# Routed experts: down products in PSUM banks 5 and 6, first rows in and last rows out through TensorE transposes

### Which function is being tuned?

```python
def expert_choice_ffn(h, w_router, wg, wu, wd):      # 16 experts; h: (1024, 1024) latent, (128, 1024) context
    cap = EC_FACTOR * N // N_EXPERTS                 # 128 latent rows, 16 context rows per expert
    aff = jax.nn.softmax((h @ w_router).astype(jnp.float32), axis=-1)
    gate, idx = lax.top_k(aff.T, cap)
    xs = h[idx]
    hid = jax.nn.silu(jnp.einsum("ecd,edf->ecf", xs, wg)) * jnp.einsum("ecd,edf->ecf", xs, wu)
    out = jnp.einsum("ecf,efd->ecd", hid, wd) * gate[..., None].astype(h.dtype)
    return jnp.zeros_like(h).at[idx.reshape(-1)].add(out.reshape(-1, D))
...
    xs = xs + g2s * fs.reshape(Bs, Ls, D_MODEL)      # h is the modulated RMS norm of xs
```

### What does the change do?

Three things change in each expert phase. Down products go to banks 5 and 6, and step f waits for the products of two steps before instead of f = 0 and 1 waiting for the last down eviction. The first expert's rows come in by one indirect DMA of whole 4 KB rows; VectorE scales them, TensorE transposes them into banks 0 and 1 (after the context products), and ScalarE and VectorE evict four blocks each with the modulation. The last expert's down results are transposed by TensorE into banks 2 and 7, the first six blocks between the down products, and VectorE and ScalarE write half of the gated rows each, which go out by one indirect DMA of whole rows. The whole-row indices and factors come from four more small products for the first and last expert.

```diff
@@ -386,6 +387,8 @@
         gate = yT[:, 1764:1772].rearrange("p (b g) -> p b g", b=2)
         scale = yT[:, 1756:1764].rearrange("p (b g) -> p b g", b=2)
         idx = yT[:, 1776:1784].bitcast(U32).rearrange("p (b g) -> p b g", b=2)
+        found_whole = yT[:, 1784:1787]
+        idx_whole = yT[:, 1788:1789].bitcast(U32)
         lower = yT[:, 1792:1920]
         iota = yT[:, 1920:2048]
         outT = yT[:, 3456:4480].rearrange("p (k c) -> p k c", k=8)
@@ -745,15 +748,17 @@
                 def scaled(e):
 
                     b = e % 2
-                    pool.wait_ge(*at(m + f"xs{b}", 64 * (e // 2 + 1)))
+                    pool.wait_ge(*at(m + f"xs{b}", 64 * (e // 2 + b)))
                     four = xs[b].rearrange("p (g c) -> p g c", g=4)
                     nc.gpsimd.tensor_tensor(four, four, scale[:, b, :].rearrange("p (g o) -> p g o", o=1).to_broadcast([P, 4, 256]),
                                             ALU.mult).then_inc(s(m + "xsc"), 1)
 
                 broadcast(1)
-                pool.wait_ge(*at(m + "idx", 1))
-                gather(0)
-                scaled(0)
+                pool.wait_ge(*at(m + "whole", 1))
+                pool.sem_inc(s("e.pool_turn"), 1)
+                pool.indirect_dma_start(
+                    out=xs[0], out_offset=None, in_=xg_d,
+                    in_offset=bass.IndirectOffsetOnAxis(ap=idx_whole, axis=0)).then_inc(s(m + "first"), 16)
                 for e in range(NE):
                     if e + 2 < NE:
                         pool.wait_ge(*at(m + "ranked", e + 1))
@@ -763,6 +768,15 @@
                         gather((e + 1) % 2)
                         scaled(e + 1)
                     pool.wait_ge(*at(m + "rows", e + 1))
+                    if e + 1 == NE:
+                        pool.wait_ge(*at(m + "lrows", 1))
+                        pool.sem_inc(s("e.pool_turn"), 1)
+                        pool.indirect_dma_start(
+                            out=xd, out_offset=bass.IndirectOffsetOnAxis(ap=idx_whole, axis=0),
+                            in_=orow[e % 2], in_offset=None, compute_op=ALU.add).then_inc(s(m + "added"), 16)
+                        pool.wait_ge(*at(m + "added", 64 * e + 16))
+                        pool.sem_inc(s(m + "scattered"), 1)
+                        continue
                     for g in range(4):
                         pool.sem_inc(s("e.pool_turn"), 1)
                         pool.indirect_dma_start(
@@ -1345,6 +1359,10 @@
                 def find_columns(e):
 
                     pe.wait_ge(*at(m + "frev", e + 1))
+                    if e in (0, NE - 1):
+                        for g in range(4):
+                            mm(ps[32 * g:32 * g + 32, 7, 256:259], spread[:, 32 * g:32 * g + 32],
+                               found_rows[:, 32 * g:32 * g + 3], start=True, stop=True, tile_position=(0, 32 * g))
                     mm(ps[:, 7, P:P + 12], spread, found_rows.rearrange("p (g r) -> p g r", g=4)[:, :, 0:3],
                        start=True, stop=True).then_inc(s(m + "ix"), 1)
 
@@ -1357,12 +1375,25 @@
                                ohc[:, e0 * CAPC:e0 * CAPC + w], start=True, stop=True)
                     i.then_inc(s(m + "cx"), 1)
 
+                def last_row(d):
+
+                    if d == 0:
+                        pe.wait_ge(*at(m + "c0ev", 3))
+                    i = tr(ps[:, (2, 7)[d // 4], (d % 4) * P:(d % 4 + 1) * P], outT[:, d, :], ident[:, :])
+                    if d % 4 == 3:
+                        i.then_inc(s(m + "lturn"), 1)
+
                 pe.wait_ge(*at(m + "oh", 1))
                 find(0)
                 find_columns(0)
                 pe.wait_ge(*at(m + "cbev", 4))
                 pe.wait_ge(*at(m + "coh", 1))
                 context_in(0, range(DK), 4)
+                for h in range(2):
+                    pe.wait_ge(*at(m + "fscaled", h + 1))
+                    for k in range(4):
+                        i = tr(ps[:, h, k * P:(k + 1) * P], xs[1][:, (4 * h + k) * P:(4 * h + k + 1) * P], ident[:, :])
+                    i.then_inc(s(m + "fturn"), 1)
                 pe.wait_ge(*at(m + "cxev", 1))
 
                 for e in range(NE):
@@ -1378,10 +1409,9 @@
                             landed(pe, uu)
                         if f == 0:
                             pe.wait_ge(*at(m + "te", e + 1))
-                        if f < 2:
-                            pe.wait_ge(*at(m + "dn", 8 * e))
-                        else:
-                            pe.wait_ge(*at(m + "hid", 8 * e + f - 1))
+                        if f == 0 and e == 0:
+                            pe.wait_ge(*at(m + "fcol", 1))
+                        pe.wait_ge(*at(m + "hid", 8 * e + f - 1))
                         if f == 6 and more:
                             pe.wait_ge(*at(m + "oh", e + 2))
                             find(1 - b)
@@ -1414,17 +1444,19 @@
                             landed(pe, ud_)
                         if d == 0:
                             pe.wait_ge(*at(m + "hid", 8 * e + 7))
-                        if d >= 2:
-                            pe.wait_ge(*at(m + "dn", 8 * e + d - 1))
+                        pe.wait_ge(*at(m + "dn", 8 * e + d - 1))
+                        if d >= 2 and not more:
+                            last_row(d - 2)
                         for k in range(DK):
                             if d == 0 and k == DK - 1:
                                 pe.wait_ge(*at(m + "hid", 8 * e + 8))
-                            last_mm = mm(ps[:, 3 + d % 2, 0:CAP], w[4 + d // 4][:, k, (d % 4) * P:(d % 4 + 1) * P],
+                            last_mm = mm(ps[:, 5 + d % 2, 0:CAP], w[4 + d // 4][:, k, (d % 4) * P:(d % 4 + 1) * P],
                                          hid[:, k, :], start=k == 0, stop=k == DK - 1)
                         last_mm.then_inc(s(m + "d"), 1)
 
-                pe.wait_ge(*at(m + "c0ev", 3))
                 pe.wait_ge(*at(m + "dn", 8 * NE))
+                last_row(6)
+                last_row(7)
                 for d in range(DK):
                     i = tr(ps[:, d // 4, (d % 4) * P:(d % 4 + 1) * P], oc[:, d, P:2 * P], ident[:, :])
                     if d % 4 == 3:
@@ -1867,6 +1899,11 @@
                     i.then_inc(s(m + "cxev"), 1)
 
                 context_in(0, range(DK), 4, 0)
+                act.wait_ge(*at(m + "fturn", 1))
+                for k in range(4):
+                    i = A(xsT[0][:, k, 0:CAPL], ps[:, 0, k * P:(k + 1) * P], ACT.Identity,
+                          scale=amul[:, l, 1, k, 0:1], bias=modc[:, l, 24 + k, 0:1])
+                i.then_inc(s(m + "fcol"), 1)
                 for e in range(NE):
                     for f in range(8):
                         act.wait_ge(*at(m + "gu", 8 * e + f + 1))
@@ -1890,10 +1927,14 @@
                         act.wait_ge(*at(m + "d", 8 * e + d + 1))
                         if d % 4 == 3:
                             give_back(base + 6 * e + 4 + d // 4)
-                        A(outT[:, d, :], ps[:, 3 + d % 2, 0:CAPL], ACT.Copy,
+                        A(outT[:, d, :], ps[:, 5 + d % 2, 0:CAPL], ACT.Copy,
                           scale=modc[:, l, 40 + d, 0:1])
-                        A(oc[:, d, CAPC * e:CAPC * e + CAPC], ps[:, 3 + d % 2, CAPL:CAP], ACT.Copy,
+                        A(oc[:, d, CAPC * e:CAPC * e + CAPC], ps[:, 5 + d % 2, CAPL:CAP], ACT.Copy,
                           scale=modc[:, l, 40 + d, 1:2]).then_inc(s(m + "dn"), 1)
+                act.wait_ge(*at(m + "lturn", 2))
+                act.wait_ge(*at(m + "scattered", NE - 2))
+                A(quarters(orow[1])[:, 4:8], plain(ps[:, 7, :], 4), ACT.Copy, scale=found_whole[:, 1:2]
+                  ).then_inc(s(m + "lrows"), 1)
                 for h in range(2):
                     act.wait_ge(*at(m + "c1", h + 1))
                     A(octr[:, 1, 512 * h:512 * h + 512], ps[:, h, :], ACT.Copy).then_inc(s(m + "c1ev"), 1)
@@ -2555,6 +2596,9 @@
 
                     b = e % 2
                     dve.wait_ge(*at(m + "ix", e + 1))
+                    if e in (0, NE - 1):
+                        cp(found_whole, ps[:, 7, 256:259])
+                        ts(idx_whole, ps[:, 7, 256:257], 0.25, None, ALU.mult).then_inc(s(m + "whole"), 1)
                     four = ps[:, 7, P:P + 12].rearrange("p (g r) -> p g r", g=4)
                     cp(gate[:, b, :], four[:, :, 1])
                     cp(scale[:, b, :], four[:, :, 2])
@@ -2586,13 +2630,35 @@
                     if e == 4:
                         dve.wait_ge(*at(m + "cxev", 5))
                     cp(xsT[b][:, :, CAPL:CAP], xc[:, e])
-                    dve.wait_ge(*at(m + "xsc", e + 1))
+                    dve.wait_ge(*at(m + "xsc", e))
                     ch(nc.vector.transpose(xsT[b][:, :, 0:CAPL].rearrange("p k (g i) -> p g k i", g=4),
                                            xs[b].rearrange("p (g k j) -> p g k j", g=4, k=8)))
                     for c in range(8):
```

(35 more changed lines are left out.)

### What does the profiler show before the change?

One profiled execution on the slowest core, in us unless ns is written; L12 is line 12 of the kernel. 1 busy time (PEld: TensorE's weight loads), 2 busy tenths in 40 slices (PEclk: granted clock), 3 DMA queues, 4 the chain that ended last, 5 costly groups with the idle time before them and its releaser, 6 DMA issues. The chain is left out here.

```text
span 3691.9 us, 52936 instructions
## 1 busy us (share of the span) xinstructions
PE 3435.2 (93%) x21688; PEld 2712.6 (73%) x21688; DVE 1971.6 (53%) x4472; ACT 795.2 (22%) x1857; POOL 623.0 (17%) x728
## 2 busy tenths in 40 slices
PE   6989999888969999999979999999996999999995
PEld 2347455786459999999955446888744999999994
DVE  5753355896355444445323665888624545554442
ACT  2121201221121111111131004666512111111112
POOL 0120000122012222222210000111101222222222
PEclk8999999999979999999989999999997999999997
DMA  9940121324228888888830111000212788888885
GB/s 362 338 138 25 44 97 62 127 111 161 80 104 272 300 298 284 284 284 289 289 121 23 46 56 62 10 18 18 98 69 89 249 284 286 304 283 289 301 286 172
DMA packets 297203, 647.27 MB, mean 175 GB/s; under 512 B 12525, under 2 KB 29313, under 8 KB 295298
## 3 DMA queue, kind: packets, MB, share of 16 engines
q1 hardware_dynamic: 244546, 508.14, 37.9%
q0 software_dynamic: 52416, 135.75, 12.7%
HBM read 580.53 MB, written 57.02 MB: 173 GB/s over the span
## 5 line engine op out<-in xcount | busy, mean ns | idle before, releaser
L1399 PE MATMUL ps<-big,ring 128*128 128x144 f32 x8192 | 1032.1, 288 | 36.9 <-ACT hT L1895 24.0
L1399 PEld LDWEIGHTS ps<-big,ring 128*128 128x128 f32 x8192 | 1014.0, 191 | 49.5 <-issue 49.5
L1422 PE MATMUL ps<-big,ring 128*128 128x144 f32 x4096 | 507.0, 286 | 0.0
L1422 PEld LDWEIGHTS ps<-big,ring 128*128 128x128 f32 x4096 | 503.9, 190 | 0.0
L2635 DVE TENSOR_TENSOR big<-big,ps 128x144 f32<-128x144 f32 x256 | 77.8, 304 | 460.8 <-ACT big L1880 457.3
L1880 ACT ACTIVATE big<-ps 128x144 f32<-128x144 f32 x256 | 74.3, 290 | 993.1 <-PE ps L1399 993.1
L768 POOL DMA_INDIRECT x_res<-big,yT x128 | 201.1, 1571 | 420.3 <-DVE big L2605 375.7
L1274 PE MATMUL ps<-ring,yT 128*128 128x512 f32 x576 | 255.9, 602 | 7.5 <-DVE yT L2429 3.5
L1028 PE MATMUL ps<-ring 128*128 128x512 f32 x576 | 250.2, 592 | 0.0
L740 POOL DMA_INDIRECT big<-x_gathered,yT x128 | 126.3, 986 | 612.7 <-issue 423.4
L1274 PEld LDWEIGHTS ps<-ring,yT 128*128 128x128 f32 x576 | 109.5, 193 | 140.5 <-issue 131.7
(11 more groups left out here) (449 smaller groups left out, 4530.8 us busy)
## 6 DMA issues: line engine op xcount, KB each, us to landing
ring<-in_moe_wg SPq DMA_DIRECT2D x64, 2048.0 KB, 10.2
ring<-in_moe_wu SPq DMA_DIRECT2D x64, 2048.0 KB, 13.2
ring<-in_moe_wd SPq DMA_DIRECT2D x64, 2048.0 KB, 11.3
ring<-in_w_mod SPq DMA_DIRECT2D x24, 2048.0 KB, 18.5
big<-aff_t POOLq DMA_DIRECT2D x30, 512.0 KB, 3.9
ring<-in_w_in_even SPq DMA_DIRECT2D x7, 2048.0 KB, 8.3
ring<-in_w_in_odd SPq DMA_DIRECT2D x6, 2048.0 KB, 7.8
big<-x_res POOLq DMA_DIRECT2D x24, 512.0 KB, 7.9
```

The costliest lines, as they stand in the source:

```text
L1399: last_mm = mm(ps[:, 3 + f % 2, g * CAP:(g + 1) * CAP], w[u - n0][:, k, c * P:(c + 1) * P], xsT[b][:, k, :], start=k == 0, stop=k == DK - 1)
L1422: last_mm = mm(ps[:, 3 + d % 2, 0:CAP], w[4 + d // 4][:, k, (d % 4) * P:(d % 4 + 1) * P], hid[:, k, :], start=k == 0, stop=k == DK - 1)
```

### How fast was the old version?

| what | value |
| --- | --- |
| time, median of 3 runs | 3691.61 us (3686.09 to 3691.95) |
| profiled execution, its own time | 3693.74 us |
| its span in the trace | 3691.9 us |
| granted TensorE clock, mean | 0.967 |
| TensorE matmul busy | 3435.2 us (93%), 21688 instructions |
| VectorE, ScalarE, GpSimd busy | 1971.6 us (53%), 795.2 us (22%), 623.0 us (17%) |
| gate/up products, L1399 | 1032.1 us busy, 36.9 us idle before them |
| down products, L1422 | 507.0 us busy, 0.0 us idle before them |
| indirect scatters, L768 | 128, 201.1 us of GpSimd |
| indirect gathers, L740 | 128, 126.3 us of GpSimd |
| weight loads of the experts, 2 MB each | landing in 10.2 (gate), 13.2 (up), 11.3 us (down) |

### Faster or slower?

Faster: a run takes 1.2% less time than it did.

The changed kernel takes 3647.76 us (median; 3646.32 to 3649.62) against 3691.78 us before (four executions each): the ratio of after to before is 0.9883, with a 95% interval of 0.9866 to 0.99, 44.0 us less. Forecast were 3650 us and 41.6 us less. The profiled execution took 3646.32 us, with a span of 3644.5 us.

The account below looks back on a forecast made before the run. TensorE was taken to set the time through both expert phases. Savings of 24.0 (boundary stops) + 4.6 (starts) + 15 (ends) - 2 (added products) = 41.6 us gave 3650 us, range 3642 to 3660.

Parts of the forecast that it names:

- the stops at expert boundaries: At 30 expert boundaries TensorE stands still 0.8 us until ScalarE evicts the last down product; removing this saves 24.0 us.
- the two phase starts: From ScalarE's context evictions to the first product: about 1.6 us instead of 3.9, saving 2.3 us a layer, 4.6 in all.
- the two phase ends: From the last down eviction to the reload: reload 7.5 us earlier in each layer, 15 us together.
- added products: Eight transposes in each last expert and the small products cost back about 2 us.
- all 24.0 us go: With banks 5 and 6 for down products, step f=0 waits for nothing fresh, so the whole 24.0 us of idle disappears.
- No give-back through the weights: Weight loads land in 10 to 13 us and are issued some 16 us before use, so no gain is lost.
- The rival: Four-slot weight ring paces experts; whole-row transfers take some 10 us longer at phase starts and ends: about 3705 us; slower 0.02.
- The first layer's end has the same chain: First layer's transpose, gating, scatter and reload shorten as in the second, 7.5 us, with TensorE idle behind them.

### Why was the prediction right, and which terms were off?

The forecast was 3650 us, 41.6 us less, from three terms: 24.0 us for the stops at expert boundaries, 4.6 us for the two phase starts, 15 us for the two phase ends, less 2 us for added products. Measured are 3647.76 us, 44.0 us less. Each of the three terms came in with its sign and from the place that was named; two sizes were off, in opposite directions: the stops were worth about 28 us, and the ends 11.55 us. These two errors, 4 us one way and 3.5 us the other, nearly cancel, so that the total came within 2.4 us is partly luck.

**The main cause is that TensorE no longer stops at the expert boundaries, about 28 of the 44 us.** Before the change the first gate/up product of an expert waited until ScalarE had emptied the last down product. The kernel before with only the down products in banks 5 and 6, and the wait gone, took 3663.59 us, 30.6 us less than the 3694.22 us of the kernel before on that chip (ratio 0.9916). The changed kernel with its separate banks kept and only that wait put back took 3679.53 us, and with shared banks and the wait 3680.86 us: the wait, not the sharing of a bank, is what costs. The forecast put the wait down to the shared banks 3 and 4. That holds only in part: the first gate/up product writes bank 3, while the last down product lies in bank 4. At a middle expert of the kernel before, bank 3 had been emptied at 3249.30 us, and TensorE stood still until 3251.49 us, for bank 4. So the wait asked for more than the sharing needs; whether a finer wait alone, with the banks shared, would have been enough was not run.

**The step that was mis-sized: "all 24.0 us go".** The forecast priced a stop at its idle time, 30 times 0.8 us. The period of a middle expert (the time from one expert's first product to the next expert's) fell by 0.94 us, from 49.05 to 48.11; over 30 boundaries that is 28 us. The missing 0.14 us stood in the busy time: a product's row lasts 286 ns, but in an unbroken run the products come every 15.69/128 = 0.123 us, because each overlaps the one before it. At a stop one overlap is lost, by these rows up to 286 - 123 = 163 ns; with the wait put back the busy time of thirteen experts rose from 625.40 to 627.61 us again, 0.17 us each. The Trainium skill's page "TensorE: Matmul & The Clock Gate" (Part 2, "Step-by-step: what each phase is for") says that the drain of one matmul overlaps the fill of the next, and that a single isolated one can't hide its drain; these rows agree.

**No give-back through the weights.** The forecast held that loads issued some 16 us ahead and landing in 10 to 13 us would keep up. In the thirteen middle experts of the changed kernel TensorE is busy for 625.40 of 625.40 us, while the DMA engines' busy share went from 0.85 to 0.87. The rival, a ring that paces the experts together with whole-row transfers that take some 10 us longer than quarters, did not occur: the whole-row scatter was the shorter one. No row gave that 10 us, nor is the rival's 3705 us worked out from rows.

**The starts, 4.6 us forecast, 3.9 measured.** From the end of the context evictions to the first product it took 1.64 us, 1.6 us forecast, against 3.94 before: 2.3 us a layer, as said. Its parts were a little off: each of ScalarE's four evictions took 0.39 us (1.54/4) and not 0.31, and the handover to TensorE 0.25 us. But the extra small products that find the whole-row indices, and their copies, start the context products 0.36 us later after the row search (7.18 against 6.82 us); the forecast had put these into its 2 us of costs.

**The ends, 15 us forecast, 11.55 measured.** The forecast said 7.5 us for each. The second layer gave 7.24: 5.8 from the scatter (from its start to the reload 6.60 us instead of 12.43) and 1.4 before it (from the last eviction to the first scatter 1.97 us instead of 3.38). With the rows still turned by TensorE but sent out in four quarters, the scatter took 12.38 us again, so it is the single whole-row transfer that gains most of the end. The first layer gave only 4.98, and 0.67 of that was lost in the reload, for a reason that was not found. The step that failed there is "The first layer's end has the same chain": the same last down products that start the scatter also free a ring slot, and a 2 MB load of the next layer's weights starts beside it. Before the change that load had 1.18 of its 2.10 MB still to move when the first of the four scatters was issued (1871.57), but was through before the fourth (1879.41), so the end of the chain did not meet it: the four took 12.17 us there and 12.43 us in the second layer. Now 1.83 MB of the load move from 1851 us on, together with the one scatter. The issues and queue shares of the changed kernel, from 1849 to 1860 us (first layer; queue, packets, MB, share of 16 engines; then us to landing):

```profile
q1 hardware_dynamic: 1040, 2.10, 56.1%
q0 software_dynamic: 144, 0.52, 25.4%
...
x_res<-big,yT POOLq DMA_INDIRECT x1, 8.0
```

And from 3604 to 3612.2 us (second layer, where no load follows):

```profile
q0 software_dynamic: 144, 0.52, 38.6%
...
x_res<-big,yT POOLq DMA_INDIRECT x1, 6.0
```

When that load was held back until the scatter had landed, the scatter took 6.93 us to the reload instead of 8.60 (one execution), but the reload then shared the engines with the load and the phase change became longer by 3.2 - 1.7 = 1.5 us. The Trainium skill's page "DMA: Bandwidth & Descriptors" (section "Issuing engines are not separate DMA queues") says that DMAs started by different engines run on the same 16 DMA engines and interleave; here a transfer issued by GpSimd was stretched by one that SyncE issued, by 1.7 to 2.0 us.

**The costs.** Six transposes among the last expert's products (two more follow them) made that expert 0.44 us longer (49.47 against 49.03 us); with 0.36 us at each start that is 1.6 us in two layers, of 2 us forecast. The products of the first layer gained 1.1 us more than those of the second. Most of that lies in the first expert's gate/up products (35.0 against 33.9 us), at a mean granted clock of 0.92 before and 0.96 after; in the second layer they took 34.3 and 34.1 us. Over the traces of all the kernels here this stretch took 34.3 to 35.0 us in the four phases whose first rows VectorE turned, and 33.9 to 34.3 us in nine of the ten in which TensorE turned them, 35.4 us in the tenth; so part of the 1.1 us is spread between executions. Why the clock rose earlier stays open.

### What carries over to other kernels?

Where two kinds of product alternate on one engine, see to it that the first of one does not wait for the last eviction of the other. Here own PSUM banks for each kind did this; whether a wait for the one bank that is needed would do was not run. Count for a stop its idle time and the one overlap of products that is lost at it, and look at the period of the loop rather than at the sum of waits. Rows that nothing hides, at the first and last iteration, are worth another path than the rows in the middle: one scatter of whole rows beat four of quarters by 3.6 to 5.8 us in each comparison. An end that comes sooner starts its transfers sooner: look at what else is released at that moment on the same DMA engines.

### What did the runs show of the hardware?

- A stop of 0.80 us between products cost 0.14 to 0.17 us of busy time besides, against an unbroken run; the rows' median duration (286 ns either way) does not show it, only the length of the stretch does.
- One accumulating scatter of 128 rows of 4 KB took 6.6 to 6.9 us from its issue to the next step with nothing beside it, 8.6 to 9.0 us beside a 2 MB load. Four scatters of 1 KB pieces with the same bytes took 12.2 to 12.8 us, of which 2.6 to 3.3 us is a pause ahead of the fourth issue that the profile puts down to nothing but issue. Scatters of middle experts show 0.30 us there. What that pause waits for stays open.
